# One layout of x in place of two: the row-scaled tile is turned on TensorE

### Which function is being tuned?

```python
h = rms_norm(x, attn_norm_g[l])     # x * rsqrt(mean(x*x) + 1e-6) * g
proj = h @ w_in[l]                  # 1024 x 2824
# from proj: convolution, gated delta rule (4 heads), window attention (8 heads)
x = x + jnp.concatenate([y_a, y_b], axis=-1) @ w_out[l]
x = x + hier_moe(rms_norm(x, ffn_norm_g[l]), ...)   # top 2 of 16 experts
```

### Which lines change?

The load of the turned x is dropped, and with it the gain on it, the spreading of the row factors and the halving of the first weight chunk. VectorE scales the rows of x in place (`scale_x`), TensorE turns the eight blocks into `pm[0]` and `pm[1]` (`turn_h`), and VectorE multiplies what it reads there by the gain (`copy_hT`). In the body the turns take the place of the second half of chunk 5, which now follows the first half directly, and `copy_hT` moves up behind V. The next load of `xt` waits for the turns. The routing of six tiles gets a buffer of its own (`routed_early`).

```diff
@@ -60,11 +60,11 @@
...
         hT = sb("hT", [KD, P])
-        xT = sb("xT", [KD, P])
...
-        rstd_diag = X[:, 0:2, CH:P]
...
+        ROUTED = NT * (6 * GROUPS + 4 + 5 * NE) + 2 * GROUPS
+        routed_early = sb("routed_early", [ROUTED])
...
-            whole, used = (xT[:, :, :].rearrange("p k n -> p (k n)"), taken_early) if early else (free, taken)
+            whole, used = (routed_early, taken_early) if early else (free, taken)
...
@@ -318,14 +315,8 @@
...
             sp.dma_start(xt[:, :], x[0, 0:P, :]).then_inc(L.x_loaded, 16)
-            sp.dma_start(xT[:, :, :], x_turned[0]).then_inc(L.xT_loaded, 16)
-
             def load_w(c):
                 c0, n = CHUNKS[c]
-                if c == 0:
-                    n //= 2
-                    sp.dma_start(w_sb[:, :, 0:n], w_in[0, :, 0:n].rearrange("(k p) n -> p k n", p=P)).then_inc(half_w_loaded, 16)
-                    c0 = n
                 sp.dma_start(w_sb[:, :, c0:c0 + n],
                              w_in[0, :, c0:c0 + n].rearrange("(k p) n -> p k n", p=P)).then_inc(w_loaded[c], 16)
...
@@ -342,10 +333,8 @@
...
             def load_x(t):
                 if later(t):
-                    sp.wait_ge(F.ssx_ready, t)
+                    sp.wait_ge(F.h_turned, t)
                     sp.dma_start(xt[:, :], x[0, bass.ts(t, P), :]).then_inc(L.x_loaded, 16)
-                    sp.wait_ge(F.hT_ready, 2 * t)
-                    sp.dma_start(xT[:, :, :], x_turned[t]).then_inc(L.xT_loaded, 16)
...
@@ -427,32 +416,27 @@
...
-            def spread_rstd(t):
-
-                pe.wait_ge(F.rstd_ready, t + 1)
-                if later(t):
-                    pe.wait_ge(F.chunk_copied, 6 * t - 1)
-                mm(spread_bank(t)[:, 0:P], ones[:, :], rstd_diag).then_inc(F.rstd_spread, 1)
+            def turn_h(t):
+                pe.wait_ge(F.h_scaled, t + 1)
+                if not isinstance(t, int) or t:
+                    pe.wait_ge(F.chunk_copied, 6 * t)
+                for k in range(KD):
+                    ins = turn(pm[k // 4][:, (k % 4) * P:(k % 4 + 1) * P], xt[:, k * P:(k + 1) * P])
+                ins.then_inc(F.h_turned, 1)
 
             def project(t, c, ks=range(KD)):
 
                 c0, n = CHUNKS[c]
                 if ks[0] == 0:
                     if c < 2:
-                        pe.wait_ge(F.hT_ready, 2 * t + 2 if c or later(t) else 1)
-                        if c and later(t):
-                            pe.wait_ge(F.chunk_copied, 6 * t)
+                        pe.wait_ge(F.hT_ready, 2 * t + 2)
                     else:
                         pe.wait_ge(F.chunk_copied, 6 * t + c - 1)
                     if isinstance(t, int) and t == 0:
-                        pe.wait_ge(w_loaded[c] if c else half_w_loaded, 16)
+                        pe.wait_ge(w_loaded[c], 16)
                 if c < 3:
                     for h in range(H):
-                        if c == t == 0 and h == H // 2:
-                            pe.wait_ge(w_loaded[c], 16)
                         for k in ks:
-                            if c == t == h == 0 and k == KD // 2:
-                                pe.wait_ge(F.hT_ready, 2)
                             ins = mm(pm[BANK[c]][:, h * P:(h + 1) * P], w_sb[:, k, c0 + h * P:c0 + (h + 1) * P], hT[:, k, :],
                                      k == 0, k == KD - 1)
                 else:
@@ -462,7 +446,7 @@
                     ins.then_inc(F.chunk_done, 1)
 
             def start(t):
-                spread_rstd(t)
+                turn_h(t)
                 project(t, 0)
 
             def front(t):
...
@@ -684,9 +668,7 @@
...
                         ins.then_inc(B.p_turned, 1)
-                        ahead(5, range(0, 4))
-                        if nn is not None:
-                            spread_rstd(nn)
+                        ahead(5)
...
@@ -734,7 +716,8 @@
...
                 ins.then_inc(B.v0_done, 1)
-                ahead(5, range(4, KD))
+                if nn is not None:
+                    turn_h(nn)
...
@@ -1330,28 +1313,19 @@
...
 
-                def gain_x(self):
-                    v.wait_ge(L.xT_loaded, 16 * self.t + 16)
+                def scale_x(self):
+                    v.wait_ge(F.ssx_ready, self.t + 1)
+                    rsqrt(self.scale_step, fs[:, 1:2], fs[:, 2:3], fs[:, 3:4], fs[:, 0:1], 1.0 / D)
+                    v.tensor_scalar(xt[:, :], xt[:, :], fs[:, 1:2], None, ALU.mult).then_inc(F.h_scaled, 1)
+                    assert self.scale_count[0] == VS, self.scale_count
+
+                def copy_hT(self):
+                    v.wait_ge(F.h_turned, self.t + 1)
                     if not later(self.t):
                         v.wait_ge(L.gain1_loaded, 16)
-                    self.scale_step(v.tensor_tensor(xT[:, :, :], xT[:, :, :], wide(gain1[:, :]), ALU.mult))
-
-                def row_factors(self):
-                    v.wait_ge(F.ssx_ready, self.t + 1)
-                    if not later(self.t):
-                        v.wait_ge(L.masks_made, 1)
-                    rsqrt(self.scale_step, fs[:, 1:2], fs[:, 2:3], fs[:, 3:4], fs[:, 0:1], 1.0 / D)
-                    v.tensor_scalar(rstd_diag, ident[:, :].rearrange("p (a n) -> p a n", a=2), fs[:, 1:2], None,
-                                    ALU.mult).then_inc(F.rstd_ready, 1)
-
-                def copy_hT(self):
-                    assert self.scale_count[0] == VS, self.scale_count
-                    v.wait_ge(F.rstd_spread, self.t + 1)
-                    if later(self.t):
-                        v.wait_ge(F.chunk_done, 6 * self.t)
                     for b in range(2):
-                        v.tensor_tensor(hT[:, 4 * b:4 * b + 4, :], xT[:, 4 * b:4 * b + 4, :],
-                                        spread_bank(self.t)[:, 0:P].unsqueeze(1).broadcast_to([P, 4, P]), ALU.mult).then_inc(F.hT_ready, 1)
+                        v.tensor_tensor(hT[:, 4 * b:4 * b + 4, :], heads(pm[b]), wide(gain1[:, 4 * b:4 * b + 4]),
+                                        ALU.mult).then_inc(F.hT_ready, 1)
 
...
@@ -1421,11 +1394,9 @@
...
-                f.tap(1)
-                n.gain_x()
-                n.row_factors()
-                f.tap(2)
-                f.tap(3)
+                for j in range(1, KW):
+                    f.tap(j)
+                n.scale_x()
                 f.gate_inputs()
                 n.copy_hT()
                 f.gate_outputs()
@@ -1542,7 +1513,7 @@
...
                     if l == 4 and nn:
-                        nn.row_factors()
+                        nn.scale_x()
...
@@ -1554,8 +1525,6 @@
...
                         pv.copy_logits()
-                    if l == 2 and nn:
-                        nn.gain_x()
...
@@ -1612,7 +1581,8 @@
...
-                        step(ins)
+                        ins.then_inc(B.top_found, 1)
+                        v.wait_ge(B.top_found, t + 1)
...
@@ -1623,6 +1593,8 @@
...
                 v.tensor_tensor(V[:, :, :], heads(pm[3]), wide(beta), ALU.mult).then_inc(B.v_ready, 1)
+                if nn:
+                    nn.copy_hT()
...
@@ -1641,8 +1613,6 @@
...
                 ins.then_inc(B.yb_ready, 1)
-                if nn:
-                    nn.copy_hT()
                 if nx:
                     v.wait_ge(B.s_done, t + 1)
                     v.tensor_tensor(S[:, :, :], S[:, :, :], heads(pm[5]), ALU.add).then_inc(B.s_updated, 1)
@@ -1867,6 +1837,8 @@
...
+            step(g.memset(upper_strict[:, :], 1.0))
+            select(upper_strict[:, :], [[1, P]], -1, -1)
...
@@ -1926,12 +1898,12 @@
...
                 if t == NT - 2:
-                    g.wait_ge(F.hT_ready, 2 * NT)
...
@@ -1941,8 +1913,6 @@
...
-            step(g.memset(upper_strict, 1.0))
-            select(upper_strict, [[1, P]], -1, -1)
```

More of the change, by code:

```diff
@@ L62, with build @@
 NSMALL = 11
-VF, VS, VB, VL = 17, 13, 40, 12
+VF, VS, VB, VL = 17, 12, 39, 12
 BIG = 1e30
-def build(nc, x, x_turned, attn_norm_g, w_in, conv_w, a_log, dt_bias, out_norm_g, q_norm_g, k_norm_g, sinks,
+def build(nc, x, attn_norm_g, w_in, conv_w, a_log, dt_bias, out_norm_g, q_norm_g, k_norm_g, sinks,
           w_out, ffn_norm_g, b_group, b_expert, w_router, w_gate_up, w_down, out, dbg=None):
@@ L86, in build @@
         upper = sb("upper", [P])
+        upper_strict = sb("upper_strict", [P])
         level_mask = sb("level_mask", [len(LEVELS), CH])
@@ L100, in build @@
         pick_sums, lg_sums = sb("pick_sums", [NL]), sb("lg_sums", [P])
-        key_mask = lg_sums
+        key_mask = sb("key_mask", [P])
         xt = sb("xt", [D])
         hT = sb("hT", [KD, P])
-        xT = sb("xT", [KD, P])
         pqkv = sb("pqkv", [3 * HP])
@@ L140, in build @@
         taken, taken_early = [0], [0]
+        ROUTED = NT * (6 * GROUPS + 4 + 5 * NE) + 2 * GROUPS
+        routed_early = sb("routed_early", [ROUTED])
         def part(*shape, early=False):
             n = int(np.prod(shape))
```

(30 more changed lines are left out.)

### Where does the old version spend its time?

The page is one execution under the profiler, slowest core; times in us unless marked ns, Lnnn a source line. Parts: engine busy times, 40 slices in busy tenths (PEclk is TensorE's granted clock), DMA queues, the critical chain, the costliest instruction groups (busy, mean ns, idle before and its releaser), DMA issues.

```text
span 980.6 us, 19083 instructions
## 1 busy us (share of the span) xinstructions
PE 929.4 (95%) x7581; PEld 682.0 (70%) x7581; DVE 593.5 (61%) x1812; ACT 234.7 (24%) x606; POOL 216.9 (22%) x302
## 2 busy tenths in 40 slices
PE   4989999999999999999999998989999999999995
PEld 4787587596686768769759675574667666777663
DVE  2356775784685687487578468788534324445443
ACT  1233231432431342234143233131001101111010
POOL 7020020020011002002002000300244454465653
PEclk9999999999999999999999999999999999999998
DMA  8920101010010110110100002811556966979621
GB/s 304 395 89 1 44 22 44 1 66 22 23 66 1 45 46 21 43 43 24 44 2 23 22 23 96 312 67 56 188 171 228 349 232 205 349 253 358 225 90 56
DMA packets 51491, 113.99 MB, mean 116 GB/s; under 512 B 11191, under 2 KB 14519, under 8 KB 51392
## 3 DMA queue, kind: packets, MB, share of 16 engines
q1 hardware_dynamic: 35072, 87.07, 24.7%
q0 software_dynamic: 14592, 25.22, 7.6%
q10 hardware_dynamic: 1728, 0.31, 0.2%
HBM read 112.54 MB, written 25.17 MB: 140 GB/s over the span
## 4 chain that ended last, share of the span: by engine, by line
PE 79%; DVE 14%; DMA 2%; issue 2%; ACT 1%; SPq 0%; POOL 0%; POOLq 0%; DVEq 0%; ACTq 0%
PE pm L417 72%; PE pm L420 6%; DVE pqkv L1398 4%; DMA w_sb<-in_w_in 2%; DVE X L1549 1%; DVE bs L1614 1%; DVE sc L1619 1%; DVE xT L1337 1%; DVE hT L1353 1%; PE pm L794 1%; DMA qkvT<-h_mid,w_sb 0%; DVE xT L1216 0%; DVE V_S L1627 0%; ACT pqkv L974 0%; DVE y_mix L1640 0%
## 5 line engine op out<-in xcount | busy, mean ns | idle before, releaser
L417 PE MATMUL pm<-hT,w_sb 128*128 128x128 f32 x1544 | 177.6, 277 | 7.3 <-DVE hT L1353 5.0
L417 PEld LDWEIGHTS pm<-hT,w_sb 128*128 128x128 f32 x1544 | 175.7, 193 | 11.9 <-DVE hT L1353 6.6
L417 PE MATMUL pm<-w_sb,hT 128*128 128x512 f32 (+1 forms) x384 | 148.0, 534 | 0.0
L1908 POOL TENSOR_TENSOR tail<-tail,rows 128x512 f32<-128x512 f32 x8 | 10.2, 1271 | 511.6 <-ACT aTm L995 511.6
L417 PE MATMUL pm<-wo_sb,pT 128*128 128x512 f32 x256 | 116.2, 603 | 4.2 <-ACT pT L1042 3.6
L417 PEld LDWEIGHTS pm<-w_sb,hT 128*128 128x128 f32 x384 | 70.8, 192 | 56.3 <-issue 52.1
L417 PE MATMUL pm<-ctmp,w_sb 128*128 128x128 f32 x768 | 88.8, 277 | 1.1 <-DVE ctmp L1696 1.1
L1398 DVE SCALAR_TENSOR_TENSOR pqkv<-ci,cw,pqkv 128x128 f32<-128x128 f32 x288 | 77.6, 343 | 19.9 <-ACT pqkv L974 19.5
L417 PEld LDWEIGHTS pm<-ctmp,w_sb 128*128 128x128 f32 x768 | 86.7, 192 | 2.6 <-issue 2.0
L417 PEld LDWEIGHTS pm<-wo_sb,pT 128*128 128x128 f32 x256 | 47.5, 193 | 56.4 <-issue 51.1
L1768 DVE TENSOR_TENSOR ci<-pm,gain 128x512 f32<-128x512 f32 x32 | 20.6, 686 | 82.7 <-PE pm L794 48.8
(11 more groups left out here) (315 smaller groups left out, 1530.5 us busy)
## 6 DMA issues: line engine op xcount, KB each, us to landing
w_sb<-in_w_gate_up SPq DMA_DIRECT2D x12, 2048.0 KB, 15.0
w_sb<-in_w_down SPq DMA_DIRECT2D x12, 1024.0 KB, 6.3
w_sb<-in_w_in SPq DMA_DIRECT2D x4, 2048.0 KB, 20.2
wo_sb<-in_w_gate_up SPq DMA_DIRECT2D x4, 2048.0 KB, 14.6
xt<-in_x SPq DMA_DIRECT2D x8, 512.0 KB, 4.6
xT<-in_x_turned SPq DMA_DIRECT2D x8, 512.0 KB, 3.5
wo_sb<-in_w_out SPq DMA_DIRECT2D x1, 4096.0 KB, 21.8
sc<-in_x SPq DMA_DIRECT2D x8, 512.0 KB, 3.5
```

The source lines that it names most:

```text
L417: return pe.matmul(o_, lhsT=l_, rhs=r_, start=start, stop=stop, skip_group_check=True)
L1908: g.tensor_tensor(qk_in[:, 0:QH, :], qk_in[:, 0:QH, :], gqk[:, None, 0:DH].broadcast_to([P, QH, DH]), ALU.mult)
```

### How fast was the old version?

| what | before |
|---|---|
| median of three runs | 984.23 us |
| the profiled execution | 982.38 us, span 980.6 us |
| TensorE busy | 929.4 us, 95% of the span |
| VectorE busy | 593.5 us, 61% |
| ScalarE busy | 234.7 us, 24% |
| GpSimd busy | 216.9 us, 22% |
| granted TensorE clock | 0.993 |
| moved by DMA in the first two slices of 24.5 us | 304 and 395 GB/s |
| chain that ended last | PE 79%, DVE 14%, DMA 2%, issue 2% |

### Faster or slower?

The edit cost 1.6% of the run time.

The changed kernel takes 1000.43 us, the median of four runs (998.24 to 1000.63), against 984.37 us before (982.5 to 985.5). The ratio is 1.0161, with a 95% interval of 1.0145 to 1.0178: 16.1 us slower. The two profiled executions lie 18.3 us apart in their spans (998.9 and 980.6), because that of before is one of the fastest of its kernel.

The account below looks back on a forecast made before the run. The prediction took the tile loop to be bound by TensorE, busy for 95% of the span. It summed 984 + 15 (six tiles at +2.5) + 0.7 (tile 6) - 1.5 (start) to about 998 us, between 990 and 1003.

Parts of the forecast that it names:

- this wait and its size: In the body, before the turns: TensorE stands still for over 2 us until ScalarE has copied chunk 5.
- The order of the chunk: In the body: chunk 5's second half (1.95 us), moved from behind V0, makes everything there about 1.5 us later.
- A body was reckoned at +2.5 us: Each of six tiles: +3.0 up to the next projection, less 0.5 given back; +15 us in all.
- 3.0 was forecast: End of a body: the next projection starts near 369.4 in place of 366.39, +3.0 us.
- 0.5 was forecast: Level 2, where VectorE's gain stood ahead of a wait of 0.49 us: that wait is given back whole.
- The forecast's steps inside: End of a body: all about 1.5 us later, copy ends near 366.3, turns to 367.4, projection near 369.4.
- The tile that has no turns but lost its filler: Tile 6: it loses its filler too, costing about 0.7 us.
- 1.5 us gained: Start: 0.5 MB fewer ahead of the second chunk, at 304 to 395 GB/s about 1.5 us back.
- The forecast's change of 14.2 us: Whole kernel: six tiles +15 us, tile 6 +0.7, start -1.5, added to 984, about 998 us.
- The condition for the other outcome: Body: if ScalarE's copy comes in time for the turns, 984 us, no slower; chances 0.06 faster, 0.04 within 0.2%.

### Why was the prediction right, and which of its terms were off?

- **The main cause is a wait of TensorE on ScalarE's order of work.** The turns of x write the PSUM banks of chunks 4 and 5, so they must wait until ScalarE has copied chunk 5 out. ScalarE does that behind the gates of the next tile, three small operations that wait for VectorE and need two table loads. Between V0 (the product from which VectorE makes V) and the turns TensorE stands idle for 2.43 us in each of six bodies, 14.6 us in all. With ScalarE's copy put ahead of the gates, and nothing else altered, the kernel took 979.82 us, against 982.57 us for the kernel before on that chip; with the copy behind them it had taken 1000.43 against 984.37. The forecast named this wait and its size ("over 2 us").
- **The order of the chunk was part of it, as forecast.** The second half of chunk 5 used to fill TensorE's time behind V0 while the gates ran; done earlier, it also makes the gates later. With that half put back behind V0, and the copy left behind the gates, a wait of 0.65 us a body was left, and the kernel took 983.12 us against 982.57 before. So the stand needs both: the copy behind the gates and the half gone from behind V0.
- **A body was reckoned at +2.5 us and measured at +2.3** in those tiles where the clock did not fall (82.5 us against 80.2): 2.8 more from the inverse's level 3 to the next projection, where 3.0 was forecast; 0.4 less where VectorE's gain no longer holds up level 3, where 0.5 was forecast; and 0.1 less further on. The forecast's steps inside come out as well: counted from level 3's product, the gates start 1.55 us later (1.5 forecast). The tile that has no turns but lost its filler was reckoned at +0.7 and cost 0.6.
- **The start was forecast on the wrong side: 1.5 us gained, 1.3 us lost.** The forecast counted only the 0.5 MB that are no longer loaded ahead of the second weight chunk. TensorE's wait for that chunk did go away (2.27 us). But the turns themselves stand on the way to the first projection, 1.94 us at the start of the run, and so does their copy to `hT` of 1.29 us: the projection starts at 12.87 us and not at 10.96. From there to the third chunk the products run slowly for longer, which takes back the rest of the gain and about 0.7 us more. Ahead of the second tile the chain of turns and copy stands once more: its projection starts at 57.68 us and not at 56.40. How long the slow products last differs: the profiled executions of three variants of the changed kernel with the same start (the copy early, the half put back, the stands filled with idle products) lost 0.4 to 0.8 us there.
- **The granted clock was left out of the sum.** After three of the six stands it fell to half for about 3.3 us, which cost 1.6 us each time; one drop of before went away together with a longer wait at level 3. That is two drops more, 3.3 us in the profiled execution, and with the start's 2.8 the largest misses of the sum. Both lie on the slow side; the bodies, reckoned a little too dear, make up some of it. The forecast's change of 14.2 us stands against 18.3 us between the profiled executions and 16.1 us between the medians.
- **The condition for the other outcome held.** The forecast said that with ScalarE's copy in time for the turns the kernel would not be slower. With the copy put ahead of the gates it was 0.4% faster than before (979.82 against 982.57 us). In a body the turns and the single load are then a gain of 0.17 us (80.04 us against 80.21); the rest of the 0.4% is mostly two drops of the clock that the kernel before has and that one has not. The loss is the stand, and the drops of the clock behind it.

The Trainium skill, page "ScalarE: Activation LUTs", section "What ACT_TABLE_LOAD costs", puts a change of tables at about 1.28 us for the load and about 2.66 us with the drain. The trace agrees with the load, 1.28 us each, but not with the sum: from the start of the first gate instruction to that of the next, with a load between them, it is 1.52 us (371.71 to 373.23), and here the measurement decides.

### What carries over to other kernels?

When an operation is moved to another engine, look for the buffer that it needs and for whoever frees it, and then for what stands ahead of that in the freeing engine's own order: here one copy of 0.37 us, which stood behind the gates with their wait for VectorE and their two table loads, cost about 2% of the kernel (1.016 of the time before against 0.996 with the copy ahead), while ScalarE as a whole was busy for 23%. Work that is taken from behind a product may have been the filler of a wait; ask what the engine does in its place before pulling it forward. And price a new step not only in the steady loop but at the start too, where nothing hides it.

### What did the runs show of the hardware?

A stand of TensorE of 2.43 us, alike in six bodies, was followed by a fall of the granted clock from 1.0 to 0.5 (2.4 to 1.2 GHz) in three of them and not in the others. In two of the three the fall came only when TensorE had been at work again for 1.2 us (at 209.9 us with the stand over at 208.7, and at 459.1 with the stand over at 457.9); in the third it came as the stand ended (124.6). Each lasted for some 3.3 us. With the stand cut to about 0.7 us, in one kernel by putting the half of chunk 5 back, in another by idle products, none followed. Another stand, between tile 6 and the last tile, had a fall at its end or just behind it in all four kernels in which it is 2.87 us long, and none in the one in which it is 2.59. The Trainium skill, page "TensorE: Matmul & The Clock Gate", section "HAM oscillation — how this bites in real kernels", tells of waits, longer ones than these, after which a kernel's next stretch starts at half clock; the trace agrees for half of the six stands, and in two of those the stretch starts at full clock and falls later. What tells the stands with a fall from those without was not tried and stays open, and so does why the kernel with the filled stands fell more often later.

At the very start of a run TensorE's products ran at 5 to 8 in a us, about as slowly as where the granted clock reads 0.50 (6 or 7 from 460 to 462 us), while here it reads 1.00. The slow stretch ended at 14 us in the kernel before and at 19 us in the changed one.
